# The low half of a weight block made by one GpSimd instruction of 128x1024 or by two of 128x512

## The diff under test

```diff
                 pool.wait_ge(w_high.s, SPLIT_NO[n] + 1)
-                for half in (slice(0, G), slice(G, 2 * G)):
-                    ins = pool.tensor_tensor(w_lo[n % RAW][:, half], w_raw[n % RAW][:, half], w_hi[SPLIT_NO[n] % HIGH][:, half].bitcast(F32), ALU.subtract)
-                ins.then_inc(w_split.s, 1)
+                pool.tensor_tensor(w_lo[n % RAW][:, :], w_raw[n % RAW][:, :], w_hi[SPLIT_NO[n] % HIGH][:, :].bitcast(F32), ALU.subtract)\
+                    .then_inc(w_split.s, 1)
```

## The program it belongs to

```python
h = rms_norm(x, W['g_mix'][l])
z = h @ W['w_in'][l]
...
x = x + (g_a * y_a + g_b * y_b + g_c * y_c) @ W['w_out'][l]
hf = rms_norm(x, W['g_ffn'][l])
x = x + (jax.nn.silu(hf @ W['w_gate'][l]) * (hf @ W['w_up'][l])) @ W['w_down'][l]
pg = jax.nn.sigmoid(rms_norm(x, W['g_ple'][l]) @ W['w_ple_gate'][l])
x = x + pg * (p_l @ W['w_ple_proj'][l])
```

## Baseline

| | before |
|---|---|
| time, three runs | 1234.19, 1237.26 and 1255.85 us; median 1237.26 us |
| span of the profiled execution, slowest core | 1229.9 us |
| spans of all cores in it | 1206.7 to 1229.9 us |
| busy: TensorE, GpSimd, VectorE, ScalarE | 84%, 61%, 51%, 49% |
| granted TensorE clock, slowest core | 0.852 |
| GpSimd low-half instruction, 128x512: shortest, median, longest | 1253, 1288, 3010 ns |
| VectorE low-half instruction, 128x1024, x14: shortest, median, longest | 1205, 1626, 2318 ns |
| GpSimd's idle time before its low halves, ended by ScalarE's high half | 461.1 us, 136 times |
| weight block, from issue to landing | 4.4 us |

### Its profile

One profiled execution on the slowest core, in us unless ns is written; L12 is line 12 of the kernel. 1 busy time (PEld: TensorE's weight loads), 2 busy tenths in 40 slices (PEclk: granted clock), 3 DMA queues, 4 the chain that ended last, 5 costly groups with the idle time before them and its releaser, 6 DMA issues.

```text
span 1229.9 us, 16521 instructions; the slowest of 8 cores (1206.7 to 1229.9 us)
## 1 busy us (share of the span) xinstructions
PE 1029.8 (84%) x6269; PEld 838.6 (68%) x6269; DVE 624.3 (51%) x1064; ACT 605.5 (49%) x1120; POOL 748.7 (61%) x568
## 2 busy tenths in 40 slices
PE   3977875899977799999999999688888888789865
PEld 2976764789954598999999998585444485322232
DVE  3598698352363452433232123943674576435564
ACT  3622335356445455555555437335558446334554
POOL 3784346049720015878778877456975536867797
PEclk9888787898987799888888988899697778789988
DMA  8752330245510014565554564336793406479973
GB/s 271 238 158 90 105 115 18 71 165 162 170 44 1 1 44 136 178 225 158 169 166 161 173 220 155 103 121 214 237 259 100 178 3 205 122 261 313 296 267 130
DMA packets 55959, 190.66 MB, mean 155 GB/s; under 512 B 8390, under 2 KB 11782, under 8 KB 55240
## 3 DMA queue, kind: packets, MB, share of 16 engines
q1 hardware_dynamic: 52808, 183.00, 46.7%
q0 software_dynamic: 288, 4.72, 1.2%
q10 hardware_dynamic: 2784, 1.89, 0.6%
HBM read 186.51 MB, written 3.07 MB: 154 GB/s over the span
## 4 chain that ended last, share of the span: by engine, by line
PE 51%; DVE 10%; POOL 7%; ACT 6%; DMA 4%; issue 2%; POOLq 0%; ACTq 0%; DVEq 0%
PE bank L601 12%; PE bank L602 12%; PE bank L603 12%; POOL w_lo L589 7%; DMA w_raw<-in_stream 4%; PE bank L1024 2%; PE bank L1009 2%; ACT w_hi L1307 1%; PE bank L1010 1%; PE bank L958 1%; DVE x_sel L2389 1%; ACT km L1307 1%; PE bank L899 1%; PE bank L909 1%; PE bank L1223 1%
## 5 line engine op out<-in xcount | busy, mean ns | idle before, releaser
L589 POOL TENSOR_TENSOR w_lo<-w_raw,w_hi 128x512 fp32r<-128x512 f32 x562 | 746.5, 1359 | 461.4 <-ACT w_hi L1307 461.1
L1307 ACT ACTIVATE w_hi<-w_raw 128x1024 fp32r<-128x1024 f32 x295 | 307.6, 1051 | 226.9 <-DMA w_raw<-in_stream 112.2
L601 PE MATMUL bank<-h_hi,w_hi 128*128 128x258 f32 x1032 | 313.9, 304 | 46.2 <-POOL w_lo L589 20.5
L602 PE MATMUL bank<-h_lo,w_hi 128*128 128x258 f32 x1032 | 309.3, 300 | 0.0
L603 PE MATMUL bank<-h_hi,w_lo 128*128 128x258 f32 x1032 | 308.6, 299 | 0.0
L601 PEld LDWEIGHTS bank<-h_hi,w_hi 128*128 128x128 f32 x1032 | 216.2, 209 | 52.0 <-DVE zt L1924 20.0
L603 PEld LDWEIGHTS bank<-h_hi,w_lo 128*128 128x128 f32 x1032 | 217.4, 211 | 0.0
L602 PEld LDWEIGHTS bank<-h_lo,w_hi 128*128 128x128 f32 x1032 | 217.3, 211 | 0.1
L1940 DVE SCALAR_TENSOR_TENSOR yconv<-u_ext,vecs,yconv 128x256 f32<-128x256 f32 x124 | 97.2, 832 | 0.6
L1924 DVE TENSOR_TENSOR zt<-bank,rstd 128x258 f32<-128x258 f32 x86 | 35.7, 421 | 107.5 <-PE bank L603 103.6
L1009 PE MATMUL bank<-w_hi,h_halves 128*97 128x512 f32 (+1 forms) x113 | 56.2, 498 | 16.6 <-POOL w_lo L589 12.1
(11 more groups left out here) (444 smaller groups left out, 1820.1 us busy)
## 6 DMA issues: line engine op xcount, KB each, us to landing
w_raw<-in_stream SPq DMA_DIRECT2D x331, 512.0 KB, 4.4
tab<-in_tab SPq DMA_DIRECT2D x1, 1734.0 KB, 22.8
xT<-in_x SPq DMA_DIRECT2D x1, 1032.0 KB, 6.8
uk<-in_uk SPq DMA_DIRECT2D x2, 512.0 KB, 7.6
uv<-in_uv SPq DMA_DIRECT2D x2, 512.0 KB, 9.0
out_ret_p<-ret_stage ACTq DMA_DIRECT2D x2, 512.0 KB, 6.9
uk_t<-in_ukt SPq DMA_DIRECT2D x2, 512.0 KB, 7.1
out_ckv_o<-ckvT ACTq DMA_DIRECT2D x2, 258.0 KB, 4.4
```

The costliest lines, as they stand in the source:

```text
L589: ins = pool.tensor_tensor(w_lo[n % RAW][:, half], w_raw[n % RAW][:, half], w_hi[SPLIT_NO[n] % HIGH][:, half].bitcast(F32), ALU.subtract)
L601: a = mm(out, w[0], rhs[0], start=first, stop=False)
L602: mm(out, w[0], rhs[1], start=False, stop=False)
L1307: return A(out, in_, ACT.Copy, **kw)
```

## Forecast, written ahead of the run

TensorE was given 51% of the chain and GpSimd 7%. Of 31 chain blocks x 0.11 = 3.4 us, 3 us was taken as gain: 1237.3 - 3 = 1234 us, range 1227 to 1241 us.

## Timing with the edit

New time over old: 1.0107, so slower.

With one instruction for a block the kernel takes 1250.05 us (median of 4 runs, 1245.98 to 1275.65), against 1235.81 us before (1234.19 to 1255.85, 4 runs): ratio 1.0107, 95% interval [1.0076, 1.0138]; the ratio leaves out one slow execution on either side, 1275.65 and 1255.85 us. It is slower, by some 14 us; 1234 us was forecast, in a range of 1227 to 1241 us.

What follows compares the result with a forecast made beforehand.

Steps and rivals of the forecast that it cites:

- It pays only where GpSimd ends the wait.: On the whole kernel: the diff changes only GpSimd's work; elsewhere a shorter instruction only lengthens GpSimd's idle time.
- within 2%: Whole kernel's time: a change of at most 2% either way, given a chance of 0.95.
- GpSimd's 7% of the chain, 85 us: In the chain that ended last: 6.9% of 1229.9 us, about 85 us, on the changed line; TensorE had 51%.
- Elements, inputs and semaphores stay, and nobody reads the first half earlier.: In each of 281 blocks: only one instruction start and end goes, since only the second half signals.
- a block gives back 0.11 us, 31 us in all and 3.4 us on the chain: GpSimd's blocks: about 2.72 to 2.61 us each; 281 x 0.11 = 31 us busy, 31 chain blocks 3.4 us.
- the 128x1 fills: Fills on GpSimd, 98 and 118 ns, taken to bound an instruction's cost apart from its elements.
- The strongest way to the other side: GpSimd's chain blocks slow from 2.72 to 3.2 us by worse memory sharing or slower elements: 15 us more, 1252 us.
- the chance given to a loss: Whole kernel: slower by over 2% was given a chance of 0.02.

## Review

### Why the prediction was wrong

The main cause: while GpSimd runs an instruction that reads SBUF, VectorE's instructions with both operands in SBUF are held until it ends. A convolution tap (a multiply-add of 128x256) takes 0.47 us undisturbed, and every tap looked at that started beside such an instruction ended 0.28 us after it. The change doubles the length of GpSimd's instructions and halves the number of places where VectorE gets in. VectorE's time above its undisturbed durations rose from 163.5 to 198.6 us a core. TensorE's waits for GpSimd fell by 28.9 us, and its waits for VectorE rose by 39.7 us. Outside the feed-forward stretch, whose time TensorE's clock sets, the kernel became 6.5 us longer in the first layer and 7.2 us in the second. With the same merging repeated on another chip, cores at equal clock took 12.3 us more, and with it in the first or in the second layer alone 4.2 and 7.9 us more.

- "It pays only where GpSimd ends the wait." This was the step that failed. It was right for the gain, and it was used as if the change could act nowhere else. GpSimd also acts where it isn't waited for, by what it keeps from VectorE. The kernel stayed within 2%, as was forecast, but moved the other way. The profile before had the signs: a VectorE multiply of one column in 128 partitions (`u_smp`) took 1.24 us, about one GpSimd half of 1.25 to 1.29 us (with GpSimd filling and not subtracting it took 0.15 us), and convolution taps of one shape took 0.47 or 1.5 us. The mean of 832 ns hid two kinds.
- GpSimd's 7% of the chain, 85 us, was read rightly, but the chain that it comes from starts at 237 us, and its shares add up to 80% of the span. It shows nothing of the stretch up to 210 us in which VectorE works through the taps. The last tap starts 4.9 us later after the change, so most of the first layer's 6.5 us are lost there.
- "Elements, inputs and semaphores stay, and nobody reads the first half earlier." The first half's end was of use to nobody's semaphore, but it was where one VectorE instruction got in. With the block cut into 960 and 64 columns, so again in two but with nearly the whole hold, the two parts outside the feed-forward stretch came within 2 us of the halves'.
- That a block gives back 0.11 us, 31 us in all and 3.4 us on the chain, had the right direction and too small a size. A block went from 2.68 to 2.47 us, twice as much. The shortest ones, 2.47 against 2.33 us, put the cost of one more undisturbed instruction at 0.14 us, where the 128x1 fills had given 0.10 to 0.12; the rest is a smaller delay beside VectorE, 0.21 us a block above the shortest before and 0.14 after. GpSimd's share of the chain fell from 7% to 1%, more than was forecast. What took its place was VectorE (10 to 13%) and the transfers of weight blocks (4 to 6%): in the second layer the chain gave GpSimd 62 us before and 16 after, VectorE 97 and 130, TensorE 173 and 191 (medians of the cores).
- The strongest way to the other side was put as a longer instruction that shares the memory worse with VectorE, at 1252 us. That lies 2 us from the measured time, by luck: it priced GpSimd's block at 3.2 us instead of 2.72. GpSimd became faster; it was VectorE that paid. So the chance given to a loss was that of an error in GpSimd's own time, and the range ended at 1241 us.
- Neither the clock nor GpSimd's earlier ends are the cause of the loss. The loss is there with the clock of the feed-forward stretch at 0.98 on all cores, and with whole blocks in the first layer alone TensorE's busy time there grew by 1.8 us and its idle time by 6.0 us. With GpSimd filling the low half instead of subtracting, its block takes 0.95 us and ends earlier still, and the first part of the kernel took 434.4 us, against 504.0 with halves.

The Trainium skill, "SBUF — State Buffer", section "Who interferes with whom", says this in general: a VectorE instruction with two SBUF inputs contends with a GpSimd instruction that reads SBUF, and not with one that only writes it. The traces agree: the taps beside a reading instruction were held for up to 2.2 us, and beside a fill of 0.95 us not at all (at most 0.49 us from start to end). The same page, in "SBUF: two separate sides", calls the shared pair an exclusive lock held for the whole instruction, "not a bandwidth split". By that rule a stall grows with GpSimd's instruction, and the trace agrees: longest taps of 0.96, 1.60 and 2.7 us for 256, 512 and 1024 columns.

What stays open: how the 13.7 us are shared out among the held instructions. The largest growths in held time are `zn` of L2673 before (some 9 us, which the next instruction, L2675, nearly gives back), the taps (some 9 us) and `mix_n` (4.3 us). Most of the first layer's loss lies in the taps' stretch; in the second layer it wasn't separated which of them sets the end of its stage, nor what the longer waits for weight blocks add.

### What to carry to other kernels

The length of a GpSimd instruction that reads SBUF is the grain at which VectorE's instructions with two SBUF operands get through, so merging such instructions has to be priced on VectorE's waits as well as on GpSimd's time. The best grain depends on who ends the wait: here instructions of 256 columns gained 10.5 us over 512 where VectorE was pressed and lost 7.1 us where GpSimd was, and 1024 columns lost in both. To see it in a profile, compare the shortest, median and longest of one VectorE shape: a longest that follows the length of GpSimd's instruction is the sign (here 1.60 us beside 1.25 us and 2.71 us beside 2.33 us, with a shortest of 0.47 us), and the mean hides it. And before a chain is used to say where a change can act, look at where the chain starts.

### What the hardware showed that was not expected

- A convolution tap of VectorE that was held ends 0.28 us after GpSimd's instruction, though undisturbed it takes 0.47 us. A multiply of one column, undisturbed 0.15 us, ends 0.02 us after it.
- A longer hold costs less than in proportion: with the hold doubled, the instructions held for over 0.3 us fell from 167 to 107, while their mean hold rose from 0.90 to 1.75 us.
- GpSimd's subtraction takes at least 0.71, 1.25 and 2.33 us for 256, 512 and 1024 columns; its fill of 1024 columns takes 0.95 us. The records of neighbouring subtractions overlap by 0.04 us in the median, so a sum of their durations is more than the time that they take.
- TensorE's granted clock in the feed-forward stretch, most of which TensorE is busy without a gap, came in steps that pairs of cores share: 245 us at 0.98, 250 to 253 us at 0.93 to 0.94, 260 us at 0.87, 266 us at 0.83, for the same instructions. Each of the last two adds 15 us or more to that of 0.98, which is more than the effect studied here, and one pair in them is enough to make the launch longer.
